# Moving the chunk products behind the last projection columns in a hybrid encoder layer on Trainium2

**Profile.** One profiled execution on the slowest core, in us unless ns is written; L12 is line 12 of the kernel. 1 busy time (PEld: TensorE's weight loads), 2 busy tenths in 40 slices (PEclk: granted clock), 3 DMA queues, 4 the chain that ended last, 5 costly groups with the idle time before them and its releaser, 6 DMA issues.

```text
span 1854.3 us, 32118 instructions; the slowest of 8 cores (1827.5 to 1854.3 us)
## 1 busy us (share of the span) xinstructions
PE 1194.5 (64%) x9987; PEld 765.7 (41%) x10108; DVE 866.5 (47%) x1740; ACT 648.2 (35%) x1539; POOL 587.2 (32%) x650
## 2 busy tenths in 40 slices
PE   1678888887768568378600977766766777677300
PEld 0344445444434445255500655444444444445200
DVE  0344565564356389723424544333433444433265
ACT  1445665565468998623200211111111111111022
POOL 2123444452244343123242433333333333331000
PEclk9899999999955899679755988888888888888655
DMA  9644443444165011498332599999999999999499
GB/s 186 123 135 123 125 126 100 122 127 121 63 187 160 8 53 53 82 215 206 112 126 91 107 195 194 193 195 190 191 192 189 193 192 194 191 190 192 128 313 336
DMA packets 143425, 288.25 MB, mean 155 GB/s; under 512 B 33268, under 2 KB 74356, under 8 KB 133020
## 3 DMA queue, kind: packets, MB, share of 16 engines
q0 software_dynamic: 63040, 134.81, 41.1%
q1 hardware_dynamic: 80220, 151.39, 27.2%
HBM read 506.47 MB, written 101.94 MB: 328 GB/s over the span
## 4 chain that ended last, share of the span: by engine, by line
DMA 36%; PE 28%; ACT 12%; issue 11%; DVE 5%; POOL 5%; ACTq 1%; POOLq 1%; SPq 1%; DVEq 0%; another core or an unknown queue 0%
DMA YT<-arena 20%; PE p_pf L441 8%; DMA arena<-ewu 4%; DMA H<-arena 4%; DMA arena<-YT 3%; DMA arena<-w_in 3%; PE p_pf L461 2%; PE p_pf L1669 2%; ACT arena L1169 2%; PE p_pf L1657 2%; ACT arena L522 2%; PE p_pf L479 1%; PE p_pb L1145 1%; PE p_pf L1708 1%; PE p_pf L456 1%
## 5 line engine op out<-in xcount | busy, mean ns | idle before, releaser
L1657 PE MATMUL p_pf<-arena 128*128 128x192 bf16 x2048 | 215.3, 272 | 164.0 <-DVE arena L1824 154.2
L1657 PEld LDWEIGHTS p_pf<-arena 128*128 128x128 bf16 x2048 | 196.3, 108 | 182.4 <-issue 170.7
L441 PE MATMUL p_pf<-arena 128*128 128x512 bf16 x976 | 257.0, 410 | 13.0 <-DMA arena<-w_in 8.7
L1745 ACT ACTIVATE arena<-p_pf 128x192 f32<-128x192 f32 x128 | 41.8, 330 | 411.9 <-PE p_pf L1657 227.5
L1572 POOL DMA_INDIRECT arena<-ewg,arena x30 | 31.2, 1039 | 409.5 <-PE p_pf L1708 376.7
L441 PEld LDWEIGHTS p_pf<-arena 128*128 128x128 bf16 x1024 | 98.8, 103 | 121.8 <-issue 33.8
L1169 ACT ACTIVATE arena<-p_pf,arena 128x512 bf16<-128x512 f32 x192 | 128.6, 825 | 14.8 <-PE p_pf L1118 14.4
L1669 PE MATMUL p_pf<-arena 128*128 128x512 bf16 x450 | 122.4, 432 | 8.5 <-issue 5.7
L1831 DVE TENSOR_TENSOR arena<-arena,p_pf 128x512 bf16<-128x512 f32 x30 | 73.0, 2433 | 108.1 <-PE p_pf L1669 108.1
L1790 DVE SCALAR_TENSOR_TENSOR arena<-arena 128x2 f32<-128x2 f32 x32 | 5.3, 165 | 200.4 <-DMA YT<-arena 200.4
L1145 PE MATMUL p_pb<-arena 128*64 128x128 bf16 (+1 forms) x1280 | 62.4, 235 | 44.8 <-POOL arena L1189 23.2
(11 more groups left out here) (250 smaller groups left out, 2653.7 us busy)
## 6 DMA issues: line engine op xcount, KB each, us to landing
arena<-ewg POOLq DMA_DIRECT2D x32, 1024.0 KB
arena<-ewu POOLq DMA_DIRECT2D x32, 1024.0 KB
arena<-ewd POOLq DMA_DIRECT2D x32, 1024.0 KB
arena<-xw SPq DMA_DIRECT2D x48, 512.0 KB, 5.0
XB<-arena SPq DMA_DIRECT2D x78, 258.0 KB, 5.7
arena<-YT SPq DMA_DIRECT2D x16, 1024.0 KB, 14.2
arena<-XB SPq DMA_DIRECT2D x62, 258.0 KB
arena<-XB SPq DMA_DIRECT2D x64, 129.0 KB
```

Of the source, the lines that this page charges most:

```text
L441: ins = e.matmul(t[:, 0:c1 - c0], lhsT=xnT[i % 2][:, c, :], rhs=win[:, c, c0:c1], start=(c == 0), stop=(c == 7))
L1657: ins = e.matmul(pf[u % 3][:, t * 256:t * 256 + CAP], lhsT=w[:, c, fc * 128:(fc + 1) * 128], rhs=xT[ex % 2][:, c, :], start=(c == 0), stop ...
L1745: e.activation(out=sgb[q % 2][:, 0:CAP], in_=pf[u % 3][:, 0:CAP], func=AF.Silu).then_inc(a_sl, 1)
```

**Timings so far.**

| | before |
|---|---|
| median of 3 runs | 1860.78 us (1860.14 to 1865.48) |
| profiled execution | 1856.06 us |
| its span on the slowest core (core 6) | 1854.3 us |
| spans of the eight cores | 1827.5 to 1854.3 us |
| mean granted TensorE clock, by core | 0.826 to 0.832 |
| PE busy | 1194.5 us (64%) |
| DVE busy | 866.5 us (47%) |
| ACT busy | 648.2 us (35%) |
| POOL busy | 587.2 us (32%) |

**Computes.**

```python
u = rmsnorm(h, norm1_w)
proj = u @ w_in                       # 1024 -> 3104 columns
gq, gk, gv, gg, glf, glb, aq, ak, av = split(proj)
# gated linear attention (GLA), both directions, in chunks:
b = cumsum(log_sigmoid(lr @ w + bias) / 16)
q_dec, k_inv, k_end = q * exp(b), k * exp(-b), k * exp(b_last - b)
o_intra  = tril(q_dec @ k_inv.T) @ v
chunk_kv = k_end.T @ v                # the chunk products
state    = state * exp(b_last) + chunk_kv
# dilated attention of aq, ak, av in three patterns, then
h = h + concat(gla_out, att_out) @ w_out
h = h + hierarchical_moe(rmsnorm(h))  # 32 experts, two per token
out = rmsnorm(h)
```

**Modification.** In `pe_A` the call that makes av's columns moves ahead of the chunk products kv: it now stands directly behind ak, inside the same condition, and kv comes last in the iteration. In the ring the claim of av moves ahead of that of kv in the same way, so that lists and program agree. The banks of the two groups, and the groups that come after them in the same bank, change with it; no other engine's program is edited, but each waits by the numbers that the lists give.

```diff
--- before.py
+++ after.py
@@ -402,12 +402,10 @@
                 row += [("v", n, (d_v, n + 1)), ("z", n, (a_z, n + 1))]
                 if is_own(n):
                     row += [("g", n, (a_g, nown(n) + 1)), ("aq", n, (a_aq, nown(n) + 1))]
-                row += [("ak", n, (a_ak, n + 1))]
+                row += [("ak", n, (a_ak, n + 1)), ("av", n, (a_av, n + 1))]
             if n > 0:
                 n_kv += (2 if has_f(n - 1) else 0) + (1 if has_b(n - 1) else 0)
                 row += [("kv", n - 1, (d_kv, n_kv))]
-            if n < NTW:
-                row += [("av", n, (a_av, n + 1))]
             for name, j, free in row:
                 U[name, j] = len(FREE)
                 FREE.append(free)
@@ -495,6 +493,7 @@
                     if n == 0:
                         e.wait_ge(c_win2[0], 32)
                     columns("ak", n, 2080, 2592)
+                    columns("av", n, 2592, 3104)
                 if j >= 0:
                     e.wait_ge(a_ke, j + 1)
                     e.wait_ge(d_v, j + 1)
@@ -505,8 +504,6 @@
                             ins = e.matmul(t[hh * 64:(hh + 1) * 64, blk * 128:(blk + 1) * 128], lhsT=ke[:, blk, hh * 64:(hh + 1) * 64],
                                            rhs=vbf[j % 2][:, h * 128:(h + 1) * 128], start=True, stop=True)
                     ins.then_inc(p_u, 1)
-                if n < NTW:
-                    columns("av", n, 2592, 3104)
 
         def act_A(e):
             e.wait_ge(c_dve, 1)
```

**Forecast.** The prediction took the first stage to be bound by a loop from z through ACT's list to ke, kv and PE's next z. Filling the wait (56.7 us) and the clock (29.2 us) gave 85.9 us off 1860.78, 1775 us; range 1766 to 1832.

**After the run.** The edit saved 4.7% of the run time.

| | before | changed |
|---|---|---|
| median of the runs | 1861.82 us (4 runs, 1860.14 to 1865.48) | 1774.40 us (4 runs, 1771.16 to 1779.51) |
| ratio to before | | 0.953, 95% interval 0.9498 to 0.9562 |
| profiled execution | 1856.06 us | 1777.50 us |
| its span, slowest core | 1854.3 us (core 6) | 1775.8 us (core 0) |
| first to last chunk product, eight cores | 444.0 to 449.1 us | 358.4 to 358.8 us |

The changed kernel takes 87 us less in the median.

What follows compares the result with a forecast made beforehand.

Steps and rivals of the forecast that it cites:

- Term 1: First stage: av's 1.83 us fits into PE's wait ahead of kv in 31 tiles, 56.7 us less.
- Term 2: First stage, PE: all 18 falls to the lower clock go, 1.62 us each in the mean, 29.2 us less.
- Terms 3 and 4: Ring of six banks, where av and kv swap banks, and stores, loads and state updates elsewhere: cost nothing.
- The sum: Whole kernel: 56.7 + 29.2 = 85.9 us off the profiled 1856.06 us gives 1770; median set at 1775.
- No more than this can come: Own tiles after the change: PE's work, 13.89 us, and the loop, 14.11 us, within 2%, leave no further gain.
- A lower clock through the stage: First stage, all eight cores: lower granted clock makes PE's work the bound; gain only 32 us, 1829; chance 0.20.
- Part of the falls staying: First stage: the 8 clock falls outside own tiles stay, 1788 us, or all 18, 1804; chance 0.14.
- Another pace-setter: First stage: ACT's list hangs on its own copies, not z; av only moves the wait, 1860 us; chance 0.04.
- the copy of av holding v: First stage: next tile's v waits for ACT's late copy of av; 6 us later means 1907 us; chance 0.05.

Runs made afterwards that it cites:

- The first experiment: Kernel before, av left behind kv, with eight extra matmuls of av's size ahead of the wait for ke: ratio 0.9831 (0.9802 to 0.986).
- the experiment with the old banks: Changed kernel's matmul order, but av and kv keep the ring banks of the kernel before: ratio to before 0.9541, beside 0.9554 for the changed kernel.

**Why the prediction was right, and where it missed.**

Term 1, the wait filled: right in size. The wait ahead of kv lost what av needs, own tiles went from 15.94 to 14.11 us and outer ones from 11.22 to 9.39 us, as worked out. Two small misses. The wait left in own tiles is 0.33 us and not 0.22 (outside 1.05 and not 0.96), since in one piece with aq and ak the moved group takes 5.34 - 3.62 = 1.72 us and not 1.83. And the count of 31 tiles was one too many: in the last tile the stage does not end with PE. Before, core 6 (timeline):

```profile
510.87 0.30 PE L505 MATMUL p_pf<-arena 128*64 128x128 bf16 x4 [2.32 <-ACT arena L594]
...
516.34 1.79 DVE L991 SCALAR_TENSOR_TENSOR arena<-arena 128x128 f32<-128x128 f32 x5 [1.11 <-SPq L311]
```

and after, core 0:

```profile
425.42 0.30 PE L504 MATMUL p_pf<-arena 128*64 128x128 bf16 x4 [0.59 <-ACT arena L591]
...
426.86 0.22 DVE L633 TENSOR_TENSOR arena<-arena 128x64 bf16<-128x64 f32 x1
...
427.23 1.04 POOL L763 TENSOR_TENSOR arena<-arena 128x512 f32<-128x512 bf16 x1 [0.61 <-DVE arena L633]
...
429.33 0.42 DVE L712 CAST arena<-p_pf 128x256 bf16<-128x256 f32 x1
...
430.24 6.35 DVE L988 SCALAR_TENSOR_TENSOR arena<-arena 128x128 f32<-128x128 f32 x16 [0.48 <-DVEq L311]
```

The next stage's first work on DVE begins 5.47 us behind the last kv but one before (516.34 - 510.87), and 4.82 us behind it now, when it starts at 430.24: 0.65 us gained instead of 1.83, because the rotation of the last keys, their squares on POOL and the maximum on DVE are last there now, and these did not move.

Term 2, the clock: right, with the count of one core taken for all. On core 6, where I counted 18 falls, first to last chunk product went from 444.0 to 358.5 us, 85.5 us against the 85.9 of the sum; over the eight cores the mean is 447.0 to 358.6, 88.4 us. Six of the other cores had more falls, 19 to 21 (core 2 5 us more of stage, worth three), and the change makes all of them alike. The first experiment shows the term by itself. The support for taking all of it did not hold: the prediction leaned on one wait of 1.90 us on core 6 without a fall, but the same wait on cores 0 and 5 (1.87 and 1.88 us) had a fall behind it (timeline of PE before, core 0; the eight matmuls take 2.50 us and not 1.90):

```profile
497.02 0.30 PE L505 MATMUL p_pf<-arena 128*64 128x128 bf16 x4 [1.87 <-ACT arena L594]
497.25 2.50 PE L441 MATMUL p_pf<-arena 128*128 128x512 bf16 x8
```

The term came in full all the same: the waits that the change left are shorter still, up to 1.46 us, and no fall followed any of them.

Terms 3 and 4, ring and queues at nothing: right. ACT's copy of av ends at 239.21 us (238.58 + 0.63), 1.6 us ahead of v at 240.80; the experiment with the old banks shows no difference, and no wait for a bank stands ahead of v or z.

The sum: 1775 forecast, 1774.4 measured. That it fits to a microsecond is partly luck: one tile too many was counted (1.2 us too much), and the core whose falls were counted had the shortest stage of all (444.0 us, mean 447.0). Between the two profiled executions the slowest span fell by 78.5 us only: the mean time up to the first transposed products of the next stage (L917, L914 after) fell by 87.3 us, from 526.1 to 438.85, while what follows took 5.7 us more in this one pair, about half of it in the expert stage (707.1 us before, 710.2 after, first to last gate matmul, mean of the cores). With one profile on each side I do not take that for an effect of the change.

"No more than this can come" was wrong, most of all outside the own tiles: it was argued from the own ones, but 1.05 us of waiting was left in each outer tile. The earlier copy of ke took the waits that were left (outer tiles from 9.39 to 8.36 us, own ones from 14.11 to 13.72), 19 us for the stage.

The rivals. A lower clock through the stage: not seen; on all eight cores the granted clock from 130 to 361 us is 1.00, at 2.4 GHz, with PE busy 220.7 to 225.4 of 231 us. The limit that the Trainium skill gives (TensorE: Matmul & The Clock Gate, "Part 1: The HAM clock gate") for dense matmuls on three or more cores of a die does not appear in any profiled execution of this stage, and not in the densest one either (200 of 200 us above). Part of the falls staying: none with all of av moved, 13 on the eight cores with half. Another pace-setter and the copy of av holding v: out by the timeline and by the ring experiment.

**What to carry to other kernels.**

When an engine waits in every iteration for a result that hangs on its own earlier work, put independent work from behind the wait ahead of it; the gain here was that work's length, 1.83 us in a tile, as it was shorter than the wait. The shares of busy time did not show it; the wait ahead of kv did. Then look at who delivers late: here the copy stood behind work in ACT's list that did not need to precede it, and moving that one instruction, with av in its old place, shortened the stage by 104 us (447.0 to 343.0) where the change gave 88. Price a wait of PE with the clock behind it, too: a third of this gain was matmuls that no longer ran at half the clock.

**What the runs showed of the hardware.**

More matmuls can make a kernel faster: 248 extra ones, of 1.83 us per eight, saved 32 us, nearly all of it since they kept PE's granted clock at 1.00 through waits that were there anyway. Falls of the clock came behind single waits from 1.87 us on: behind 2 of 8 of 1.87 to 1.90 us in the kernel before, 5 of 72 of 1.92 us with half of av moved. Behind waits of 1.46 us and less no run had one, but a wait of 3.17 us had none either (kernel before, core 7), so the length of one wait does not settle it. In the profiled executions of the changed kernel and of the one with the early copy of ke, all eight cores ran this stage's matmuls from 130 to 330 us with PE busy 96 to 100% at a granted clock of 1.00.
